# Semaphores of nineteen stages: two ranges in turn and one barrier between stages

**Profiler page.** How to read it: one execution, slowest core, us unless ns; L and a number is a source line. 1 busy time by engine, 2 the same in 40 slices (tenths; PEclk the granted TensorE clock), 3 DMA queues, 4 the chain that set the end, 5 groups by cost and what they waited for, 6 DMA issues and landing times. The chain is left out here.

```text
span 4081.0 us, 33096 instructions
## 1 busy us (share of the span) xinstructions
PE 3178.8 (78%) x10192; PEld 1855.6 (45%) x10192; DVE 2614.9 (64%) x5466; ACT 731.2 (18%) x1774; POOL 1243.7 (30%) x1030
## 2 busy tenths in 40 slices
PE   6997988767775856447867354899999999999994
PEld 3553436453442524113524254455555555555552
DVE  2221112088773888644846997678887888778876
ACT  1110011015221134011221054111111111111111
POOL 0000000033342322322422375334444444444442
PEclk9998998885797956669978677899999999999997
DMA  4002103327896234977963069999999999999996
GB/s 137 6 16 88 48 17 116 139 60 279 323 377 247 63 114 178 344 277 265 401 242 108 1 205 282 363 408 392 415 410 408 407 415 410 410 406 405 406 401 250
DMA packets 316820, 1044.53 MB, mean 256 GB/s; under 512 B 125523, under 2 KB 158435, under 8 KB 229603
## 3 DMA queue, kind: packets, MB, share of 16 engines
q0 software_dynamic: 95728, 687.91, 42.1%
q1 hardware_dynamic: 215522, 346.08, 23.9%
q10 hardware_dynamic: 5392, 8.42, 0.6%
HBM read 988.04 MB, written 54.29 MB: 255 GB/s over the span
## 5 line engine op out<-in xcount | busy, mean ns | idle before, releaser
L199 POOL DMA_INDIRECT lk_rows<-in_expert_uv,lk_ids x640 | 964.7, 1507 | 1590.6 <-DVE lk_sums L240 1492.2
L209 DVE SCALAR_TENSOR_TENSOR lk_rows<-lk_rows,lk_z_rows 128x1024 f32<-128x1024 f32 x648 | 784.9, 1228 | 252.8 <-DMA lk_rows<-in_expert_uv,lk_ids 237.4
L240 DVE SCALAR_TENSOR_TENSOR lk_sums<-lk_rows,lk_weights,lk_sums 128x1024 f32<-128x1024 f32 x647 | 829.8, 1283 | 37.9 <-DVE lk_sums L240 0.9
L2013 PE MATMUL ps<-zT_C,ex_u 128*128 128x384 f32 x2048 | 692.6, 500 | 88.4 <-DVE ex_a L2052 50.3
L2026 PE MATMUL ps<-ex_a,ex_v 128*128 128x384 f32 x2048 | 687.2, 496 | 60.2 <-DVE accT L2061 47.6
L2013 PEld LDWEIGHTS ps<-zT_C,ex_u 128*128 128x128 f32 x2048 | 400.1, 196 | 375.6 <-issue 79.0
L2026 PEld LDWEIGHTS ps<-ex_a,ex_v 128*128 128x128 f32 x2048 | 394.8, 194 | 347.5 <-DVE accT L2061 60.6
L217 ACT ACTIVATE lk_weights<-lk_weights 128x2 f32<-128x2 f32 x324 | 66.1, 204 | 1690.9 <-DVE lk_rows L209 1690.7
L1606 POOL MEMSET rtA_scores<- 128x128 f32 x2 | 0.4, 206 | 746.6 <-POOLq L86 746.6
L2061 DVE TENSOR_TENSOR accT<-accT,ps 128x384 f32<-128x384 f32 x248 | 126.4, 547 | 77.6 <-PE ps L2026 77.6
L1919 PE MATMUL ps<-ga_onehot_i,ga_onehot_j 128*128 128x128 f32 x768 | 105.1, 301 | 73.6 <-issue 63.2
(11 more groups left out here) (483 smaller groups left out, 3885.7 us busy)
## 6 DMA issues: line engine op xcount, KB each, us to landing
ex_u<-in_expert_uT SPq DMA_DIRECT2D x128, 512.0 KB, 14.8
ex_v<-in_expert_v SPq DMA_DIRECT2D x128, 512.0 KB, 12.1
gate_scratch<-ga_stage SPq DMA_DIRECT2D x6, 4096.0 KB, 29.5
ex_gates<-gate_scratch SPq DMA_DIRECT2D x128, 192.0 KB, 8.4
mgA_w<-in_w_merge SPq DMA_DIRECT2D x8, 1792.0 KB, 7.2
mgB_w<-in_w_merge SPq DMA_DIRECT2D x8, 1792.0 KB, 9.0
mgC_w<-in_w_merge SPq DMA_DIRECT2D x8, 1792.0 KB, 12.2
lk_rows<-in_expert_uv,lk_ids POOLq DMA_INDIRECT x640, 11.1
```

The source lines that it names most:

```text
L199: pool.indirect_dma_start(out=self.slot[:, s, :], out_offset=None, in_=self.a["expert_uv"], in_offset=bass.IndirectOffsetOnAxis(ap=index, ...
L209: self.nc.vector.scalar_tensor_tensor(out=u, in0=u, scalar=1.0, in1=self.z[:, t % 2, :], op0=ALU.mult, op1=ALU.mult, accum_out=self.w[:, t ...
L240: self.nc.vector.scalar_tensor_tensor(out=total, in0=v, scalar=w, in1=total, op0=ALU.mult, op1=ALU.add).then_inc(self.added, 1)
L2013: last = nc.tensor.matmul(ps[:, n % HB, 0:DENSE], U[:, n % UB, k, :], zD[:, k, :], start=(k == 0), stop=(k == KD - 1))
```

**Old kernel.**

- median of 3 runs: 4081.79 us (4064.76, 4081.79, 4083.87)
- profiled execution: 4082.75 us, its span 4081.0 us
- busy: PE, DVE, POOL, ACT: 78%, 64%, 30%, 18% of the span
- mean granted clock of TensorE: 0.865 of full speed
- DMA: 1044.53 MB, mean 256 GB/s

**Computes.**

```
z  = rms_norm(x);  q, k, v, gates = split(z @ w_in)
r  = rms_norm(retention(rq, rk, rv))              # 4 heads, chunks of 128, running state
a  = rms_norm(diff_attention(aq, ak, av))         # 4 heads, (A1 - lambda * A2) V
m  = sig(ga) * (r @ w_br_ret) + sig(gb) * (a @ w_br_att)
h  = x + m @ w_out;  z2 = rms_norm(h)
s  = top 16 of (z2 @ w_query) . sub_keys, per head (8 heads), out of 128 * 128 experts
h += sum_k gate_k * gelu(expert_u[s_k] . z2) * expert_v[s_k]
y  = rms_norm(h)
```

**Change tried.** Semaphores are no longer made one by one as a scope needs them. The class `Numbers` takes 156 numbers in a row: 36 for semaphores that outlast a stage (`keep`), and two ranges of 60. A stage takes its semaphores from one range, the next stage from the other, and so in turn. When a stage begins, its first instruction is GpSimd's clear of the whole other range, that of the stage before. Nothing is cleared between stages, nothing is incremented by hand, the barriers L81 and L86 are gone, and all thresholds are lower by one. At the end of the program stand one clear of all 156 numbers and one barrier.

```diff
-        self.eng.wait_ge(self.sem, ONE + self.base + self.n)
+        self.eng.wait_ge(self.sem, self.base + self.n)
...
+class Numbers:
+    KEPT, STAGE = 36, 60
+
+    def __init__(self, nc):
+        self.nc, first = nc, min(nc.free_semaphores)
+        self.all = range(first, first + self.KEPT + 2 * self.STAGE)
+        assert all(n in nc.free_semaphores for n in self.all)
+        self.kept = iter(self.all[:self.KEPT])
+        self.turns = [self.all[self.KEPT + u * self.STAGE:self.KEPT + (u + 1) * self.STAGE] for u in range(2)]
+        self.stage = 0
+
+    def keep(self, name):
+        return self.nc.alloc_semaphore(name, next(self.kept))
+
+    def next_stage(self):
+        if self.stage:
+            self.nc.gpsimd.sem_clear(self.turns[1 - self.stage % 2])
+        self.stage += 1
+        return iter(self.turns[1 - self.stage % 2])
+
+    def done(self):
+        self.nc.gpsimd.sem_clear(self.all)
+        self.nc.all_engine_barrier()
...
 class Scope(ExitStack):
+    numbers = None
     def __init__(self, nc):
         super().__init__()
-        self.nc, self.sems, self.queued = nc, [], []
+        self.nc, self.mine = nc, self.numbers.next_stage()
     def sem(self, name):
-        self.sems.append(self.enter_context(self.nc.semaphore(name)))
-        return self.sems[-1]
-
-    def queue_sem(self, name):
-        self.queued.append(self.enter_context(self.nc.semaphore(name)))
-        return self.queued[-1]
-
-    def zero(self):
-        for s in self.sems + self.queued:
-            self.nc.gpsimd.sem_clear(s)
-        self.nc.all_engine_barrier()
-
-    def start(self):
-        for s in self.sems:
-            self.nc.gpsimd.sem_inc(s, ONE)
-        self.nc.all_engine_barrier()
-        self.callback(self.zero)
+        return self.enter_context(self.nc.semaphore(name, next(self.mine)))
 
     def block(self):
-        self.start()
         return self.enter_context(self.nc.Block())
...
-        look_scope = top.enter_context(Scope(nc))
-        look = Lookup(nc, a, mem, look_scope, h_dram, z_dram, sum_dram, B.att)
-        look_scope.start()
+        look = Lookup(nc, a, mem, numbers, h_dram, z_dram, sum_dram, B.att)
...
-        with Scope(nc) as ret:
-            w_ret = mem.place("w_ret", [P, KD, WR], NORM, RET)
-            w_ret_in = [ret.queue_sem(f"w_ret_loaded{b}") for b in range(WR // BANK)]
-            ret.callback(ret.zero)
+        w_ret = mem.place("w_ret", [P, KD, WR], NORM, RET)
+        w_ret_in = [numbers.keep(f"w_ret_loaded{b}") for b in range(WR // BANK)]
...
-class OutWeights(Scope):
+class OutWeights:
...
-        self.loaded = [self.queue_sem(f"w_out_loaded{half.name}{b}") for b in range(2)]
-        self.callback(self.zero)
+        self.loaded = [numbers.keep(f"w_out_loaded{half.name}{b}") for b in range(2)]
```

More of the change, by code:

```diff
@@ L146, with __init__ @@
     SLOTS = 7
-    def __init__(self, nc, a, mem, ctx, h_dram, z_dram, sum_dram, first):
+    def __init__(self, nc, a, mem, numbers, h_dram, z_dram, sum_dram, first):
         self.nc, self.a, self.h_dram, self.z_dram, self.sum_dram = nc, a, h_dram, z_dram, sum_dram
@@ L158, in __init__ @@
         self.slot = keep("rows", [P, self.SLOTS, 2 * D], first)
-        self.landed = [ctx.queue_sem(f"lk_landed{s}") for s in range(self.SLOTS)]
-        self.z_in, self.h_in, self.stored = ([ctx.queue_sem(f"lk_{n}{u}") for u in range(2)] for n in (
+        self.landed = [numbers.keep(f"lk_landed{s}") for s in range(self.SLOTS)]
+        self.z_in, self.h_in, self.stored = ([numbers.keep(f"lk_{n}{u}") for u in range(2)] for n in (
             "z2_rows_loaded", "h_rows_loaded", "sums_stored"))
         self.dotted, self.gelu_done, self.weighed, self.added = (
-            ctx.sem("lk_" + n) for n in ("dotted", "gelu_done", "weighed", "added"))
+            numbers.keep("lk_" + n) for n in ("dotted", "gelu_done", "weighed", "added"))
         self.steps = [(t, k) for t in range(LT) for k in range(PICKS)] + [(LT, k) for k in range(PH)]
@@ L195, in gather @@
         if n >= self.SLOTS:
-            pool.wait_ge(self.added, ONE + n - self.SLOTS + 1)
+            pool.wait_ge(self.added, n - self.SLOTS + 1)
         if t and k == min(self.SLOTS, PH) - 1:
@@ L238, in add @@
         else:
-            dve.wait_ge(self.added, ONE + n)
+            dve.wait_ge(self.added, n)
             self.nc.vector.scalar_tensor_tensor(out=total, in0=v, scalar=w, in1=total, op0=ALU.mult,
@@ L274, in build @@
 def build(nc, a, stop=99):
-    top = ExitStack()
-    with top:
-        mem = Memory(nc)
+    with ExitStack() as top:
+        mem, numbers = Memory(nc), Numbers(nc)
+        Scope.numbers = numbers
         def dram(name, shape, dt=F32):
@@ L327, in build @@
                 sample_phase(nc, a, ps, ident, mem, p, rows_s, lam, look)
[L328 to L330 removed]
+            w_out = OutWeights(a, mem, numbers, p)
+            merge_phase(nc, a, ps, mem, p, w_out, lookup)
+            residual_phase(nc, a, ps, ident, mem, p, w_out, h_dram, z_dram, lookup)
             routing_phase(nc, a, ps, ident, mem, p, look, picks if p is C else None, gs_dram, is_dram)
@@ L335, in build @@
         final_phase(nc, a, ps, ident, mem, accT, look, h_dram, sum_dram)
+        numbers.done()
 def norm_phase(nc, a, ps, ident, mem, of_tile, lam, w_ret, w_ret_in):
@@ L400, in _ @@
                 if t == 0:
-                    dve.wait_ge(s_const, ONE + n)
-                dve.wait_ge(turned[u], ONE + it + 1)
+                    dve.wait_ge(s_const, n)
+                dve.wait_ge(turned[u], it + 1)
                 nc.vector.tensor_tensor(
@@ L643, in chunk @@
                     ins.then_inc(sq_step if h < RH - 1 else squares, 1)
-                act.wait_ge(mean, ONE + t + 1)
+                act.wait_ge(mean, t + 1)
                 nc.scalar.activation(st[:, 2, :], st[:, 1, :], ACT.Sqrt).then_inc(root, 1)
             def keep_out(t):
-                act.wait_ge(turned, ONE + t + 1)
+                act.wait_ge(turned, t + 1)
                 if t >= FIRST + 2:
-                    act.wait_ge(r_stored[t % 2], ONE + 16 * len([x for x in range(FIRST, t) if x % 2 == t % 2]))
+                    act.wait_ge(r_stored[t % 2], 16 * len([x for x in range(FIRST, t) if x % 2 == t % 2]))
                 nc.scalar.activation(of_tile[t].columns(of_tile[t].r, t) if t < FIRST else columns[:, t % 2, :, :],
@@ L1425, in _ @@
             for u in range(2):
-                sp.wait_ge(z_out[u], ONE + 16 * sum(v == u and rows_wanted(t) for i, v, it, t, lo, rows in tiles))
+                sp.wait_ge(z_out[u], 16 * sum(v == u and rows_wanted(t) for i, v, it, t, lo, rows in tiles))
         @block.gpsimd
@@ L1435, in keep @@
             def keep(i, u, it, t, lo, rows):
-                act.wait_ge(turned[u], ONE + it + 1)
+                act.wait_ge(turned[u], it + 1)
                 nc.scalar.activation(half.columns(half.z, t, rows),
@@ L1453, in _ @@
             for u in range(2):
-                act.wait_ge(out[u], ONE + 16 * sum(v == u for i, v, it, t, lo, rows in tiles))
+                act.wait_ge(out[u], 16 * sum(v == u for i, v, it, t, lo, rows in tiles))
         @block.tensor
@@ L1460, in product @@
                 if it:
-                    pe.wait_ge(added[u], ONE + it)
+                    pe.wait_ge(added[u], it)
                 for b in range(2):
@@ L1495, in _ @@
                                         ALU.add).then_inc(added[u], 1)
-                dve.wait_ge(squared[u], ONE + it + 1)
+                dve.wait_ge(squared[u], it + 1)
                 nc.vector.tensor_scalar(st[0:rows, u, 1:2], st[0:rows, u, 0:1], 1.0 / D, EPS,
                                         ALU.mult, ALU.add).then_inc(mean[u], 1)
-                dve.wait_ge(root[u], ONE + it + 1)
+                dve.wait_ge(root[u], it + 1)
                 nc.vector.reciprocal(st[0:rows, u, 3:4], st[0:rows, u, 2:3]).then_inc(inverse[u], 1)
-                dve.wait_ge(inverse[u], ONE + it + 1)
+                dve.wait_ge(inverse[u], it + 1)
                 if it:
-                    dve.wait_ge(turned[u], ONE + it)
-                    dve.wait_ge(z_out[u], ONE + 16 * sum(v == u and rows_wanted(y) for j, v, _, y, _, _ in tiles[:i]))
+                    dve.wait_ge(turned[u], it)
+                    dve.wait_ge(z_out[u], 16 * sum(v == u and rows_wanted(y) for j, v, _, y, _, _ in tiles[:i]))
                 nc.vector.scalar_tensor_tensor(out=z[0:rows, u, :], in0=h[0:rows, u, :], scalar=st[0:rows, u, 3:4],
@@ L1926, in _ @@
                 s, part, local = n % SETS, n // PER, n % PER * GT
-                act.wait_ge(done, ONE + n + 1)
+                act.wait_ge(done, n + 1)
                 if part >= 2 and local == 0:
-                    act.wait_ge(out[part % 2], ONE + 16 * (part // 2))
+                    act.wait_ge(out[part % 2], 16 * (part // 2))
                 nc.scalar.activation(stage[:, part % 2, :, local:local + GT].rearrange("p i t -> p t i"),
@@ L1942, in _ @@
             for u in range(2):
```

(4 more changed lines are left out.)

452 lines of the change are left out of this document (225 added, 227 removed).

**After the run.** The edit saved 1.7% of the run time.

| | before | changed |
|---|---|---|
| median | 4082.15 us (4 runs) | 4011.5 us (4 runs, 4006.42 to 4012.03) |
| ratio | | 0.9834, 95% interval 0.9806 to 0.9861 |
| profiled execution | 4082.75 us, span 4081.0 | 4011.72 us, span 4009.9 |

The changed kernel is 1.7% faster: 70.7 us by the medians, 71.0 us by the two profiled executions. The forecast was 4009, in a range of 3988 to 4032. The interval of the ratio allows a saving of 57 to 79 us, so the 1.7% are clear of the noise, but the medians alone don't fix the saving to a few microseconds.

A forecast was written before the change was run, and what follows sets the result against it. The prediction took dead gaps between stages, not a single engine, as what the change could remove: 4082.75 - 73.3 + 0.4 + 0.3 = 4010.2 us, the median 1.0 below the profiled execution, so 4009 us, range 3988 to 4032.

The forecast's parts named there:

- The bound: Between stages: no single engine bounds; the next stage hangs on the last barrier's release, so gap time removed comes off.
- The sum: Start, 18 stage changes and end: 73.3 us of gaps removed, 0.4 and 0.3 us given back.
- What is kept: Program's end keeps one clear and one barrier, 0.4 us; 18 clears at stage heads cost 0.3 us on the path.
- Rival A: At stage changes: gaps cover code fetches after branches, which would then show, 12 to 52 us; chance 0.10.
- Rival B: Stage heads and end: a range is cleared semaphore by semaphore, 4.5 us per 60, time up to 4102 us; chance 0.02.
- Rival C: At the first stage change: loads in flight hide the gap, costing 4.3 us, 4014 us; chance 0.04.
- Rival D: Whole program: the median falls on the lower of the same program's time levels, 3992 us; chance 0.15.
- The clock: TensorE at stage starts: it begins at the lower clock level with or without the gap; costed at nothing.
- The signs I had named: Changed profile: first load some 0.1 us after the block's barrier, 19 clears of 0.044 us, A's routing wait about 5.8 us.

The follow-up runs named there:

- run 2: Kernel before without the 392 increments by one, thresholds lower by one, clears and all barriers kept; 4044.1 us, ratio to before 0.9928.
- run 3: Changed kernel with two more barriers at each of the 18 stage changes, one on either side of the clear; 4020.6 us, 19.3 more than the changed kernel.
- run 6: Kernel before with a scope's clears issued as one clear per unbroken range of numbers, increments and barriers kept; 4051.2 us, ratio to before 0.9942.
- run 5: Kernel before once more, no edit; 4079.8 us, ratio 1.0015 to the kernel before run beside it.
- run 4: Changed kernel with the clear at each stage's head issued twelve times; 4011.9 us, 10.5 more than the changed kernel beside it.
- run 11: Changed kernel with five gathers ahead at the end of a call in place of seven, second measurement; 3986.4 us, ratio to before 0.9783.

**Why the prediction was right.**

- **The bound.** "The whole stage hangs on that release" held. Runs 2, 3 and 6 took parts of the gaps away or put them back, and each time the medians moved by about the gaps' own length (29.7 for 29.7, 19.3 for 18.1, 22.6 for 24.9 us), with intervals of 7 to 8 us to either side. The traces are sharper. Leave out the sample and the expert stage, and the other 17 stages took 2273.6 to 2276.6 us in four traces of the kernel before and its relatives (the first, runs 5, 2 and 6), and 2274.8 to 2278.7 us in three of the changed kernel. By the means, 1.3 us came back there, 0.7 of them the clears named below.
- **The sum.** 73.3 - 0.4 - 0.3 = 72.6 us were forecast; 72.1 us are in the fixed parts of the traces, and 70.7, 72.5 and 71.5 us in the medians of three comparisons, and 67 to 79 us is what the intervals of all three allow. The fixed parts are the right sum. That the result fits it to 2 us is partly luck: the first pair of traces differs by 71.0 us only because the sample stage's 8.3 us and the expert stage's 9.6 us nearly cancel, run 5's trace of the kernel before is 59.9 us above the first of the changed kernel, and some 4 us of the sample stage may be a price of the change that the sum did not have.
- **What is kept.** This term was mis-sized. I took a clear of a range for one instruction at the price of one, 0.044 us; it took 0.352 for 60 numbers and 0.872 for 156. The program's end kept 1.1 us and not 0.4. On the path at the heads the clears cost 0.35 us twice (retention and gates), 0.7 us where I took 0.3. Together the miss is 1.1 us, small because so few heads wait for GpSimd. The reason given for the lower bound, one instruction at one instruction's price, was wrong; the size of the term was saved by the path.
- **Rival A, the code fetches.** Nothing of it on the path. At 17 of the 18 changes SyncE's first load follows the release after 0.05 to 0.07 us, as it did before; at the 18th, gates, GpSimd's IOTA follows its clear after less than 0.1 us. TensorE, where its work waits for nothing (the three attention stages and the final one), starts within 0.03 us in both kernels. The branches are the same, the gap before them is gone, and a fetch that needs 0.58 us had no gap to hide in. An engine that waits for a load anyway could still hide one. The rule of the Trainium skill (Runtime: NRT & Kernel Launch, Instruction fetch mechanics) on taken branches may hold for targets outside the fetched pages; no such stall shows on the path at these 18 changes of stage. GpSimd's shorter stream shows in the queue of instruction packets, 85 in place of 96, and that is all.
- **Rival B, semaphore by semaphore.** Half true, which I had not expected: the price does grow with the range, at 0.0054 us for each number, a tenth of the 0.059 at which it would have decided had every head been on the path. And run 4 shows that its place was wrong in most stages.
- **Rival C, the DMAs.** At the first change, where w_ret was in flight, TensorE again waited for the MEMSET and not for weights, and VectorE's first instruction was again released by TensorE, after a shorter wait. Retention took 325.9 to 326.6 us in the three traces of the changed kernel, against 325.8 and 326.1 before, so the gap's 4.3 us did not come back:

```profile
67.87 0.69 DVE L589 TENSOR_TENSOR ret_t<-ps,ret_cos 128x512 f32<-128x512 f32 x1 [21.27 <-PE ps L516]
```

- **Rival D, another level.** No second level shows. The kernel before ran from 4059.4 to 4089.7 us over some 45 executions, the changed one from 3995.4 to 4012.0 over 13. The expert stage alone, 1472.8 to 1487.6 us with the same instructions, is a part of this.
- **The clock.** It was costed at nothing, and no stage length speaks against that. In A's routing TensorE still begins at the lower level, with 0.51 granted from 782.6 to 790.0. The mean over the span rose from 0.865 to 0.872; leaving out 68.4 us of gaps, mostly at 0.50, gives 0.871 by itself (an estimate from those numbers).
- **The signs I had named.** The wait for the first load of A's routing is 4.92 us; I had said about 5.8. The rest is the load itself: TensorE started 3.6 us after its issue (782.63 to 786.24), where it had been 4.5. There are 19 clears in place of 415, as said, but not of 0.044 us each.

**What to carry to other kernels.**

A barrier is cheap here (0.28 us); what costs is the serial work that one engine does between two barriers while the others stand, so read a gap event by event and count the instructions in it. Here such gaps came off the time nearly in full, with the engines idle in them, the DMA too in all but the first, and with the next stage's first loads behind them. Then look at who arrives last at the barrier that stays: here it was GpSimd, draining behind gathers that the next stage could issue itself, and leaving two of them to it was worth another 18 us. And compare stage by stage in more than one trace: two stages that moved by 8 and 10 us in one pair hid each other in the total.

**What the runs showed of the hardware.**

- A clear of a range of semaphores takes longer the more numbers it has: 0.044 us for one, 0.352 for 60, 0.872 for 156. Single clears followed each other at some 0.075 us.
- GpSimd's drain behind its last gather lasted 9.6 to 13.0 us at five stage ends of the changed kernel and 8.8 to 12.5 us at the same five in run 11, 12.1 and 12.4 us in merge B. A barrier right behind a gather waits for that.
- The expert stage, with the DMA at a share of 0.99 throughout, took from 1472.8 to 1487.6 us in executions of the same instructions, at the same mean granted clock of 0.96. A single pair of traces can't tell a change of 10 us in such a stage from chance.
